# TensorE's second-layer attention moved five ticks later, its evictions one head later, the query evictions two ticks earlier against TensorE

## The diff under test

`LEAD = 5` ticks are put between the scores of the first and of the second head on TensorE, and all later pieces of its attention move by as much. On ScalarE the eviction of a head's transposed attention moves to the next head's turn. The norm and everything behind it come two ticks later. ScalarE's query evictions stand two ticks earlier in relation to `Q_END`, and so on the same ticks as before, and the search keeps its ticks.

```diff
-HEAD = 2
+HEAD, LEAD = 2, 5
...
-NORM_O = ATT_T + DH * HEAD + 2
+NORM_O = ATT_T + DH * HEAD + 4
...
-SEARCH_T, PAIR_T = Q_END[0] + 4, 15
+SEARCH_T, PAIR_T = Q_END[0] + 2, 15
...
                 scores(first)
+                at(t + LEAD)
                 scores(first + 1)
                 for n in range(first, first + DH):
-                    at(t + HEAD * (n - first + 1))
+                    at(t + LEAD + HEAD * (n - first + 1))
                     if n + 2 < first + DH:
                         scores(n + 2)
                     attn_transposes(n)
                     if n > first:
                         outputs(n - 1)
+                at(t + LEAD + HEAD * DH + 1)
                 outputs(first + DH - 1)
...
             def diff(m, t):
                 w, first = (m + 1) * P, m * DH
+
+                def attn_turned(n):
+                    act.wait_ge(S("attn_transposed"), n + 1)
+                    if n >= first + 2:
+                        act.wait_ge(S("diff_o_done"), n - 1)
+                    evicted(x1(X_ATT, 512 + n % 2 * 256, w), bank(2 * m + n % 2)[:, 0:w], "attnT_ready")
+
                 exps(first, m)
                 for n in range(first, first + DH):
                     at(t + HEAD * (n - first + 1))
                     if n + 1 < first + DH:
                         exps(n + 1, m)
-                    act.wait_ge(S("attn_transposed"), n + 1)
-                    if n >= first + 2:
-                        act.wait_ge(S("diff_o_done"), n - 1)
-                    evicted(x1(X_ATT, 512 + n % 2 * 256, w), bank(2 * m + n % 2)[:, 0:w], "attnT_ready")
+                    if n > first:
+                        attn_turned(n - 1)
+                at(t + HEAD * DH + 2)
+                attn_turned(first + DH - 1)
+                at(t + HEAD * DH + 3)
                 act.wait_ge(S("diff_o_done"), first + DH)
...
-                    at(t + Q_END[b])
+                    at(t + Q_END[b] - 2)
                     act.wait_ge(S("half_used"), 24 * m + 16 + 2 * (b + 1))
                     evicted(x1(X_QRY, b * 512, 512), bank(4 + b), "qry1_evicted")
-                    at(t + Q_END[b] + 2)
+                    at(t + Q_END[b])
                     act.wait_ge(S("scores1_done"), 4 * m + b + 1)
...
-                at(t + HEAD * DH + 2)
+                at(t + HEAD * DH + 4)
                 dve.wait_ge(S("o1_squares"), m + 1)
```

## What the kernel has to compute

```python
# layer 1, differential attention: 8 heads, two softmaxes each, 128-query blocks
s = jnp.einsum('bqhmd,bkhmd->bhmqk', q_blk, k)
p = jax.nn.softmax(jnp.where(mask, s, -jnp.inf), axis=-1)
attn = p[:, :, 0] - lam * p[:, :, 1]
o = jnp.einsum('bhqk,bkhv->bqhv', attn, v)
o = rmsnorm(o, g_norm) * (1.0 - lambda_init)
# after each mixer: retrieval of experts
qry = (x_blk @ w_query).reshape(T, 8, 2, 128)
scores = jnp.einsum('thpd,hpnd->thpn', qry, sub_keys)
idx, best_s = ...            # 16 best of 16 x 16 candidates, per head
gate = jax.nn.softmax(best_s, axis=-1)
act = jax.nn.gelu(jnp.einsum('thkd,td->thk', expert_u[idx], x_blk))
out = jnp.einsum('thk,thkd->td', gate * act, expert_v[idx])
```

## The kernel as it stood

| | before |
|---|---|
| three runs, median | 1709.33 us (1705.98 to 1714.19) |
| the profiled execution | 1708.71 us, span 1706.6 us |
| TensorE busy | 1418.2 us, 83% |
| VectorE busy | 968.1 us, 57% |
| ScalarE busy | 361.4 us, 21% |
| GpSimd busy | 1080.4 us, 63% |
| moved by DMA | 619.36 MB, mean 363 GB/s |
| expert sums (line 523) | 2048 matmuls of 643 ns; idle before them 212.2 us |
| diagonals (line 868) | 512 of 389 ns |

### Profiler output for the unedited kernel

One profiled execution on the slowest core, in us unless ns is written; L12 is line 12 of the kernel. 1 busy time (PEld: TensorE's weight loads), 2 busy tenths in 40 slices (PEclk: granted clock), 3 DMA queues, 4 the chain that ended last, 5 costly groups with the idle time before them and its releaser, 6 DMA issues.

```text
span 1706.6 us, 14138 instructions
## 1 busy us (share of the span) xinstructions
PE 1418.2 (83%) x4185; PEld 704.9 (41%) x4185; DVE 968.1 (57%) x2457; ACT 361.4 (21%) x945; POOL 1080.4 (63%) x1044
## 2 busy tenths in 40 slices
PE   7998868778798799679898889868889887777777
PEld 6555663233343343334564334334356333333333
DVE  3219776587774533464456675566446887554441
ACT  4121122022021211242212031134212111211112
POOL 2003566777777776477656766547765777777772
PEclk9999888889998899789999889979999989899998
DMA  9226779999999999999999999989999999999995
GB/s 350 108 99 241 238 255 376 399 409 408 408 389 410 389 398 403 366 344 398 407 402 405 409 390 401 403 327 369 400 406 380 387 409 392 403 410 409 409 409 200
DMA packets 184835, 619.36 MB, mean 363 GB/s; under 512 B 18420, under 2 KB 18456, under 8 KB 184760
## 3 DMA queue, kind: packets, MB, share of 16 engines
q0 software_dynamic: 151184, 551.68, 83.3%
q1 hardware_dynamic: 33200, 66.72, 10.5%
q10 hardware_dynamic: 376, 0.05, 0.0%
HBM read 617.34 MB, written 1.05 MB: 362 GB/s over the span
## 4 chain that ended last, share of the span: by engine, by line
PE 47%; DMA 22%; POOL 17%; issue 9%; DVE 3%; ACT 1%; SPq 0%; ACTq 0%; POOLq 0%; DVEq 0%
PE banks L523 28%; DMA arena<-in_peer_u_dram,hnT 16%; POOL arena L296 13%; PE banks L411 5%; POOL raw L296 4%; PE banks L547 3%; PE banks L663 3%; PE banks L498 3%; DMA arena<-in_peer_v_dram,hnT 3%; DMA raw<-in_peer_u_dram,hnT 2%; DVE arena L1338 2%; PE banks L389 2%; DMA arena<-in_peer_w_query_dram 1%; ACT hnT L868 1%; DMA arena<-in_peer_sub_keys_dram 1%
## 5 line engine op out<-in xcount | busy, mean ns | idle before, releaser
L523 PE MATMUL banks<-arena,hnT 128*128 128x512 f32 x2048 | 1014.3, 643 | 212.2 <-ACT hnT L868 167.2
L296 POOL DMA_INDIRECT arena<-in_peer_v_dram,hnT x512 | 533.3, 1042 | 291.8 <-PE banks L523 183.5
L523 PEld LDWEIGHTS banks<-arena,hnT 128*128 128x128 f32 x2048 | 406.1, 205 | 751.6 <-issue 533.0
L1338 DVE CUSTOM_DVE_ANT_0 arena<-arena,hrows 128x1024 f32<-128x1024 f32 x256 | 312.6, 1224 | 292.6 <-DMA arena<-in_peer_u_dram,hnT 291.6
L1338 DVE CUSTOM_DVE_ANT_0 raw<-raw,hrows 128x1024 f32<-128x1024 f32 x256 | 313.1, 1225 | 279.4 <-DMA raw<-in_peer_u_dram,hnT 278.8
L296 POOL DMA_INDIRECT raw<-in_peer_u_dram,hnT x256 | 270.6, 1057 | 216.4 <-DVE hnT L1446 133.3
L296 POOL DMA_INDIRECT arena<-in_peer_u_dram,hnT x256 | 267.4, 1045 | 90.6 <-issue 76.2
L868 ACT ACTIVATE hnT<-ident,hnT 128x128 f32<-128x128 f32 x512 | 164.7, 389 | 65.5 <-PE banks L523 51.2
L862 ACT ACTIVATE hnT<-hnT 128x8 f32<-128x8 f32 x64 | 13.0, 208 | 707.0 <-DVE hnT L1338 706.9
L547 PE MATMUL banks<-arena,work 128*128 128x512 f32 x256 | 124.5, 595 | 4.5 <-ACT work L893 4.5
L547 PEld LDWEIGHTS banks<-arena,work 128*128 128x128 f32 x256 | 48.9, 192 | 66.7 <-issue 61.6
(11 more groups left out here) (205 smaller groups left out, 781.5 us busy)
## 6 DMA issues: line engine op xcount, KB each, us to landing
arena<-in_diff_w_in_dram SPq DMA_DIRECT2D x24, 1024.0 KB, 12.3
arena<-in_peer_w_query_dram SPq DMA_DIRECT2D x16, 1024.0 KB, 12.5
arena<-in_gla_w_in_dram POOLq DMA_DIRECT2D x5, 2048.0 KB, 24.7
arena<-in_peer_w_query_dram SPq DMA_DIRECT2D x4, 2048.0 KB, 8.5
arena<-in_peer_v_dram,hnT POOLq DMA_INDIRECT x512, 7.9
arena<-in_diff_w_out_dram SPq DMA_DIRECT2D x8, 1024.0 KB, 12.4
work<-in_gla_w_out_dram POOLq DMA_DIRECT2D x2, 2048.0 KB, 40.4
raw<-in_peer_u_dram,hnT POOLq DMA_INDIRECT x256, 7.9
```

The source lines that it names most:

```text
L296: pool.indirect_dma_start(rows(n), None, table.rearrange("l e d -> (l e) d"), bass.IndirectOffsetOnAxis(ap=places[:, o:o + 1].bitcast(u32) ...
L523: last = nc.tensor.matmul(bank(2 * (tile % NT) + half), diags[:, n % BUFS * P:(n % BUFS + 1) * P], v_rows(n)[:, half * 512:(half + 1) * 51 ...
L1338: V.tensor_tensor_reduce(out=u_rows(n), in0=u_rows(n), in1=hrows[:, o // SLOTS, :], scale=1.0, scalar=0.0, op0=ALU.mult, op1=ALU.add, accu ...
```

## A guess before measuring

The prediction took transfers to bound the kernel outside the second layer's attention. Of 23 us missing in the two attentions it left 13 us as remaining loss, giving 1699 us, range 1685 to 1714.

## On the chip

Slower: a run takes 2.0% more time than it did.

| | before | after |
|---|---|---|
| median, 10 runs each | 1711.81 us | 1748.98 us |
| span of the profiled execution | 1706.6 us | 1744.6 us |
| TensorE busy | 1418.2 us | 1433.2 us |
| VectorE busy | 968.1 us | 966.3 us |
| ScalarE busy | 361.4 us | 360.8 us |

The kernel became slower: the ratio is 1.0205, 95% interval 1.0161 to 1.0248. The same bytes move, and VectorE and ScalarE are as busy as before. The rest of the loss is waiting.

A forecast was written before the change was run, and what follows sets the result against it.

The forecast's parts named there:

- What bounds the kernel: Outside the second layer's attention, transfers bound the kernel, in most windows at 402 to 405 GB/s; attentions fall to 309 and 280.
- The 23 us: Transfer time missing in the two attentions, about 10 us in the first tile and 12.5 in the second; the most to win.
- The ring: In the attention heads, TensorE's next two diagonals come after ScalarE's exponentials: about 8 us a head second tile, 6.5 first.
- the gathers already under way hide part of that: In the attentions, gathers under way hide part of the longer rounds; remaining loss put at 13 us instead of 23.
- the strongest way to the other side: Rounds of 8 us for six heads in both tiles, nothing hidden: adds 2 x 12 us, ends near 1718 us; slower 0.15.
- The wait of 9.75 us that should nearly vanish: After the first head's scores TensorE holds expert sums for VectorE's mask; one wait per tile, half of the 23 us.
- The later pieces: Behind the heads, later query blocks keep their distance to the search, whose ticks do not move; no cost was given.

## Looking back

### Why the prediction was wrong

The prediction said 1699 us, faster; the kernel took 1748.98 us, against 1711.81 us before.

**The main cause.** The change made the expert sums wait, in every head, for two diagonals that ScalarE makes only after the exponentials of the head that TensorE has just scored. Scores, mask and maximum, exponentials, eviction, diagonal and sums then run one after the other, a closed ring of 9.2 us a head in the second tile and 8.0 us in the first, where the kernel before took about 6. With those two diagonals made ahead of the exponentials, and TensorE's five ticks (steps of the expert stream) kept, a head took 5.1 and 4.5 us and the kernel 1692.26 us: 57 us less than the changed kernel, and 20 us less than the one before. With three ticks instead of five, which also puts the diagonals first, it took 1698.22 us.

**What bounds the kernel: right for the part that the change touches.** The prediction said that the transfers bound the kernel outside the attentions. In slices of 43 us they do run at 380 to 410 GB/s outside the two attentions, from about 300 us to the last slice (the first 250 us, at 99 to 350 GB/s, lie ahead of the change), and what the attentions lack accounts for the time. Against 403 GB/s, window by window, the changed kernel lacks 59 us there and the kernel before 23 us; the difference of 36 us is nearly the whole loss of 37 us. The 23 us were also called the most that can be won, and the best kernels tried, at 1692 us, won 20.

**The ring: seen, and mis-sized.** The prediction named this ring and put it at about 8 us a head for the second tile and 6.5 us for the first; it measured 9.2 and 8.0 us. Its links were right: rounds with neither of two disturbances take 7.6 us in the second tile and 6.5 us in the first. The two disturbances, which the sum put at nothing, add about 18 us over the twelve rounds. In seven of them the two sums took 5.1 to 6.4 us instead of 3.6, with a granted clock of 0.57 to 0.72 over them, that is, part of the time at the lower of its two levels, 1.2 instead of 2.4 GHz; over the sums that took 3.70 us it was 1.00. The page "TensorE: Matmul & The Clock Gate" of the Trainium skill, Part 1, says that the clock is throttled by default and that activity releases it. The trace agrees as far as all these slow sums stand behind a wait; but other sums behind a wait as long ran at the full clock. And two rounds of each tile hold table loads of 1.28 us, as ScalarE changes between the exponential and the GELU; one such round of the second tile took 10.8 us (scores at 1184.10 and 1194.91 us).

**The step that failed: "the gathers already under way hide part of that", 13 us left of the 23 us that the attentions lacked.** Next to nothing of the rounds was hidden. Each round lets through two rows of each kind, 2.1 MB, which the stream alone would take in 5.2 us at 403 GB/s. The twelve rounds took 103 us, 40 us more than that, and the windows of the heads lack 39 us. Eight buffers can cover a single stop, but not a loss that comes again in every round. Another 20 us are missing behind the last head, where the kernel before lacks 5 and the prediction put nothing; with the two diagonals made first, they fell to 10. The better sum was the one given as the strongest way to the other side: the ring at 8 us a head instead of 6, nothing hidden, at 1718 us. Even that was too small by 31 us, since the rounds were longer and nothing was counted behind the last head.

**The wait of 9.75 us that should nearly vanish: it moved, but what it cost went.** In the kernel before, TensorE waited this long for VectorE's mask ahead of the second head's scores. In the changed kernel the sums ahead of these scores wait 8.43 us in the second tile and 5.21 us in the first, now for ScalarE. ScalarE holds its next diagonals behind the first head's exponentials, and these wait for VectorE to come to its tick and make the maximum, as TensorE did before. The page "PSUM — Partial Sum Buffer" of the Trainium skill, section Engine vs sequencer instructions, says that ScalarE's queue is a strict FIFO. The trace agrees, with the diagonals starting at 1170.73 us straight behind the eviction that began at 1170.47 us, and never ahead of it. So the wait did not vanish as forecast. Yet the transfers no longer suffer by it: in the kernel before GpSimd then waited 15.7 us for the sums, to 1127.4 us, and the rate fell to 34 GB/s from 1126 to 1130 us. In the changed kernel it waited 7.4 us, and the rate was 409 GB/s from 1120 to 1144 us, until the rounds behind it brought it down. The prediction had booked half of the gain on this wait, and as far as the transfers show, this half was there; the rounds took more than it gave.

**The later pieces: nearly right.** The prediction took it that the later norm, projection and queries cost nothing. Alone, on the kernel before, they made it slower by a ratio of 1.0053 (1.0017 to 1.0090). What of this remains in the whole change is open.

### What to carry to other kernels

When one engine's work is moved by some ticks against the others, count for every engine what it has produced by that tick and what the consumer needs by then; a distance that comes out as exactly zero closes a ring through all of them. A ring's cost is its whole round against the time in which the bound resource would do the same work, times the rounds (here 40 us, and 39 were missing); buffers hid a single stop of 8.43 us here, but not a loss that came again in each round. Look for the one product that stands behind a wait for no reason (here two diagonals behind the exponentials) and move that first: it was worth 57 us, more than the change itself was meant to win.

### What the runs showed of the hardware

The same two expert sums took 3.60 us without a wait before them, 3.70 us behind all four waits of 1.86 us in the first tile of the changed kernel, and 5.40 us behind three of the four waits of 2.45 us in its second tile. Over those of 3.70 us the granted clock was 1.00, over those of 5.40 us 0.68. So a wait that closes a ring cost a second time, through the clock: the granted clock was 0.84 from 1180 to 1200 us there, and 1.00 from 1120 to 1160 us, in the second tile's attention, once the ring was open.
